# The residual of a mixture-of-experts layer kept in the accumulator banks, with the last norm read from there

## The edit

ScalarE copies each half of x2 into its bank (4 to 7) as it becomes ready, so that the experts' sum starts from x2; the first scatter then adds instead of opening the bank. The router, the ranks, the counts, the turned gates and the first gather use banks 0 to 3. The counts are copied to the on-chip memory. At the end nothing is added: tile 0's mean square is taken by VectorE's statistics from the banks, tile 1's by ScalarE's squares, and the scaled results are written from the banks, three halves by VectorE and one by ScalarE and GpSimd. The semaphores of the last weight loads are shared between experts.

```diff
-        FIRST = ((2, 0, 1), (3, 1, 2), (4, 2, 4), (5, 4, 6), (2, 6, KC))
+        FIRST = ((3, 0, 1), (2, 1, 2), (3, 2, 4), (2, 4, 6), (3, 6, KC))
...
@@ gpsimd
-            for t in range(TT):
-                pool.wait_ge(x3_ready, 2 * t + 2)
-                g.tensor_tensor(x_scaled[:, t, :], x3[:, t, 512:D], final_g[:, 512:D], ALU.mult).then_inc(x3_scaled, 1)
+            pool.wait_ge(y_scaled, 1)
+            g.tensor_tensor(y_final[:, 0, 512:D], y_final[:, 0, 512:D], final_g[:, 512:D], ALU.mult).then_inc(y_out_late, 1)
@@ scalar
+            def keep(n):
+                act.wait_ge(x2_ready, n + 1)
+                half = x[:, n // 2, n % 2 * 512:(n % 2 + 1) * 512]
+                s.activation(ps[:, 4 + n, :].rearrange("p (q r) -> p q r", r=W1_ROWS), chunks_in_order(half),
+                             ACT.Copy).then_inc(x_kept, 1)
             half_squares(0, 0)
             half_squares(0, 1)
             second_root(0)
+            keep(0)
+            keep(1)
             half_squares(1, 0)
+            keep(2)
             logits_out(0)
             half_squares(1, 1)
             second_root(1)
             logits_out(1)
+            keep(3)
...
-            for t in range(TT):
-                for half in range(2):
-                    act.wait_ge(x3_ready, 2 * t + half + 1)
...
+            def last_square(half):
+                act.wait_ge(moe_done, 3 + half)
+                s.activation(last_junk[:, half * 512:(half + 1) * 512], moe_ps(1, half), ACT.Square,
+                             accum_out=st(S_X3 + 2 + half)).then_inc(last_squares, 1)
+            last_square(0)
+            act.wait_ge(last_mean, 1)
+            s.activation(st(S_X3 + 1), st(S_X3 + 1), ACT.Sqrt, bias=eps[:, :]).then_inc(last_root, 1)
+            last_square(1)
+            act.wait_ge(last_squares, 2)
+            act.wait_ge(last_mean, 2)
+            s.activation(st(S_X3 + 3), st(S_X3 + 3), ACT.Sqrt, bias=st(S_X3 + 2), scale=1.0 / D).then_inc(last_root, 1)
+            act.wait_ge(last_scale, 1)
+            s.activation(y_final[:, 0, 512:D], moe_ps(0, 1), ACT.Copy, scale=st(S_X3 + 1)).then_inc(y_scaled, 1)
+            act.wait_ge(y_out, 3)
+            act.dma_start(out_d[:, 1, 512:D], y_final[:, 1, 512:D]).then_inc(stored, 16)
@@ vector
             one_hots(routes[:, 0, :])
+            v.tensor_copy(cnt_sb, ps[:, 2, 2 * EXPERTS:3 * EXPERTS]).then_inc(cnt_kept, 1)
...
-            def last_residual(t, half):
-                dve.wait_ge(moe_done, 2 * t + half + 1)
...
+            for half in range(2):
+                dve.wait_ge(moe_done, half + 1)
+                link(v.bn_stats(st(S_BN + 6 * half, 6), moe_ps(0, half)))
+            v.bn_aggr(st(S_MV, 2), st(S_BN, 12)).then_inc(last_aggr, 1)
+            dve.wait_ge(last_aggr, 1)
+            v.scalar_tensor_tensor(out=st(S_X3 + 1), in0=st(S_MV), scalar=st(S_MV), in1=st(S_MV + 1),
+                                   op0=ALU.mult, op1=ALU.add).then_inc(last_mean, 1)
+            dve.wait_ge(last_squares, 1)
+            v.tensor_scalar(st(S_X3 + 2), st(S_X3 + 2), 1.0 / D, EPS, ALU.mult, ALU.add).then_inc(last_mean, 1)
+            def scale_ready_for(t):
+                dve.wait_ge(last_root, t + 1)
+                v.reciprocal(st(S_X3 + 2 * t + 1), st(S_X3 + 2 * t + 1)).then_inc(last_scale, 1)
+                dve.wait_ge(last_scale, t + 1)
+            def final(t, half):
                 c = slice(half * 512, (half + 1) * 512)
+                v.scalar_tensor_tensor(out=y_final[:, t, c], in0=moe_ps(t, half), scalar=st(S_X3 + 2 * t + 1), in1=final_g[:, c],
                                        op0=ALU.mult, op1=ALU.mult).then_inc(y_out, 1)
+            scale_ready_for(0)
+            final(0, 0)
+            scale_ready_for(1)
+            final(1, 0)
+            final(1, 1)
@@ tensor
+                if n >= 2:
+                    pe.wait_ge(x2_feat, n - 1)          # second_turn, banks 0 and 1 by turns
...
-            mm(ps[:, 6, EXPERTS:2 * EXPERTS], before[:, :], chosen[:, 1, :], start=False, stop=True).then_inc(ranks_done, 1)
-            for t in range(TT):
-                last = mm(ps[:, 7, 0:EXPERTS], ones_bf[:, :], chosen[:, t, :], start=(t == 0), stop=(t == TT - 1))
-            last.then_inc(counts_done, 1)
+            mm(ps[:, 2, EXPERTS:2 * EXPERTS], before[:, :], chosen[:, 1, :], start=False, stop=True, skip_group_check=True)
+            mm(ps[:, 2, 2 * EXPERTS:3 * EXPERTS], ones_bf[:, :], chosen[:, 1, :], start=False, stop=True,
+               skip_group_check=True).then_inc(ranks_done, 1)
...
-                if bank in [b for b, _, _ in FIRST[:n]]:
-                    pe.wait_ge(first_ready, 1)
+                if n == 1:
+                    pe.wait_ge(cnt_kept, 1)
+                if n >= 2:
+                    pe.wait_ge(first_ready, n - 1)
...
-                    combine(0, opens=True)
+                    pe.wait_ge(x_kept, 4)
+                    combine(0)
```

More of the change, by code:

```diff
@@ L182, in hybrid_block_kernel @@
         extra = sb("extra", [P, 3, EXPERTS])
+        cnt_sb = extra[:, 2, :]
         spare = units(SPARE)
@@ L216, in hybrid_block_kernel @@
         final_g, b2_sb = late[:, 0, :], late[0:EXPERTS, 1, :]
-        x_scaled = late[:, 1, :].rearrange("p (t n) -> p t n", t=TT)
-        x3 = units(SLAB).rearrange("p (t d) -> p t d", t=TT)
+        y_final = units(SLAB).rearrange("p (t d) -> p t d", t=TT)
         rows_sb = sig.rearrange("p i s -> p (i s)")
@@ L293, in hybrid_block_kernel @@
         END = [(e,) + job for e in range(EXPERTS - 1 - IN_PAIRS, EXPERTS) for job in (FINE if e == EXPERTS - 1 else PAIRS)]
-        end_in = {job[:2]: sem(f"end_in{job[0]}_{job[1]}") for job in END if job[1] not in (0, 4, 8)}
+        end_in = {k: sem(f"end_in{k}") for k in sorted({job[1] for job in END}) if k not in (0, 4, 8)}
+        end_jobs = {(e, k): 16 * sum(1 for e2, k2, _ in END if k2 == k and e2 <= e) for e, k, _ in END if k in end_in}
         dve_step, act_step, pool_step = sem("dve_step"), sem("act_step"), sem("pool_step")
@@ L312, in hybrid_block_kernel @@
         half_square, half_mean, scale_ready = sem("half_square"), sem("half_mean"), sem("scale_ready")
+        x_kept, cnt_kept = sem("x_kept"), sem("cnt_kept")
         mixed_done, x2_ready, heads_mixed = sem("mixed_done"), sem("x2_ready"), sem("heads_mixed")
@@ L316, in hybrid_block_kernel @@
         gates_ready = sem("gates_ready")
-        ranks_done, counts_done, gates_turned, gates_t_ready = sem("ranks_done"), sem("counts_done"), sem("gates_turned"), sem("gates_t_ready")
+        ranks_done, gates_turned, gates_t_ready = sem("ranks_done"), sem("gates_turned"), sem("gates_t_ready")
         jobs_ready = sem("jobs_ready")
@@ L329, in hybrid_block_kernel @@
         last_squares, last_mean, last_root = sem("last_squares"), sem("last_mean"), sem("last_root")
-        last_scale, x3_scaled = sem("last_scale"), sem("x3_scaled")
+        last_scale, y_scaled, last_aggr = sem("last_scale"), sem("y_scaled"), sem("last_aggr")
         block = ctx.enter_context(nc.Block())
@@ L431, in _ @@
                 sp.wait_ge(units_used, used_by(e - 1, k + count - 1))
-                load(sp, e, k, count, k).then_inc(end_in[e, k] if (e, k) in end_in else main_in[k // 4], 16)
+                load(sp, e, k, count, k).then_inc(end_in[k] if k in end_in else main_in[k // 4], 16)
             sp.wait_ge(jobs_ready, 1)
@@ L445, in _ @@
                 sp.wait_ge(y_out, t + 1)
[L446 to L449, removed]
+                sp.dma_start(out_d[:, t, 0:512], y_final[:, t, 0:512]).then_inc(stored, 16)
+            sp.wait_ge(y_out_late, 1)
+            sp.dma_start(out_d[:, 0, 512:D], y_final[:, 0, 512:D]).then_inc(stored, 16)
             sp.wait_ge(stored, 16 * 2 * TT)
@@ L602, in logits_out @@
                 act.wait_ge(router_done, t + 1)
-                s.activation(logit_parts[:, t, :], ps[:, 4 + t, 0:P], ACT.Copy).then_inc(logits_split, 1)
+                s.activation(logit_parts[:, t, :], ps[:, 2 + t, 0:P], ACT.Copy).then_inc(logits_split, 1)
+            def keep(n):
[3 more added lines that the diff above has]
+                             ACT.Copy).then_inc(x_kept, 1)
             half_squares(0, 0)
@@ L831, in features @@
                 dve.wait_ge(x2_turned, n + 1)
-                turned_out(n, 4 * (n % 2), n // 2, ffn_g[:, 4 * (n % 2):4 * (n % 2) + 4]).then_inc(x2_feat, 1)
+                turned_out(n % 2, 4 * (n % 2), n // 2, ffn_g[:, 4 * (n % 2):4 * (n % 2) + 4]).then_inc(x2_feat, 1)
             def choose(t):
@@ L837, in choose @@
                 dve.wait_ge(scale_ready, t + 1)
-                link(v.scalar_tensor_tensor(out=logits[:, t, 0:EXPERTS], in0=ps[:, 2 + t, 0:EXPERTS],
+                link(v.scalar_tensor_tensor(out=logits[:, t, 0:EXPERTS], in0=ps[:, t, 0:EXPERTS],
                                             scalar=st(S_X2 + 2 * t + 1), in1=router_b[:, :], op0=ALU.mult, op1=ALU.add))
@@ L864, in _ @@
             for t in range(TT):
```

(61 more changed lines are left out.)

## What the kernel has to compute

```python
def rms_norm(x, g):
    y = x * lax.rsqrt(jnp.mean(x * x, axis=-1, keepdims=True) + 1e-5)
    return y * g

    x = x + jnp.concatenate([g_out, d_out], axis=-1) @ w_out   # x2 in this text
    x = x + moe(rms_norm(x, ffn_norm_g), router_w, router_b,   # x3 in this text
                w_mlp1, b_mlp1, w_mlp2, b_mlp2)
    return rms_norm(x, final_norm_g)
```

## Baseline

| what | value |
|---|---|
| time, median of 3 runs | 1037.53 us (1036.93 to 1037.65) |
| profiled execution: own time | 1038.52 us |
| profiled execution: span | 1036.6 us |
| mean granted TensorE clock | 0.985 |
| TensorE matmul (PE) busy | 992.2 us, 96% |
| VectorE (DVE) busy | 229.5 us, 22% |
| ScalarE (ACT) busy | 150.6 us, 15% |
| GpSimd (POOL) busy | 25.3 us, 2% |
| DMA queue of the weights (q1) | 422.08 MB, 96.5% of 16 engines |
| chain that ended last | PE 62%, DMA 35%, DVE 1% |

### Its profile

One profiled execution on the slowest core, in us unless ns is written; L12 is line 12 of the kernel. 1 busy time (PEld: TensorE's weight loads), 2 busy tenths in 40 slices (PEclk: granted clock), 3 DMA queues, 4 the chain that ended last, 5 costly groups with the idle time before them and its releaser, 6 DMA issues.

```text
span 1036.6 us, 11074 instructions
## 1 busy us (share of the span) xinstructions
PE 992.2 (96%) x4556; PEld 379.8 (37%) x4556; DVE 229.5 (22%) x621; ACT 150.6 (15%) x264; POOL 25.3 (2%) x29
## 2 busy tenths in 40 slices
PE   8999999999999999998999999999999999999896
PEld 6655433333333333333333333323333333333232
DVE  2082442222222221111122222201122222111013
ACT  2051210111111111110111110101111011111113
POOL 1600000000000000000000000000000000000000
PEclk9999999999999999999999999999998999999998
DMA  9998699999999999999999999999999999999993
GB/s 342 368 425 363 222 344 403 429 422 430 413 432 430 431 434 427 431 415 431 427 436 432 426 437 432 425 437 432 425 440 430 424 429 435 424 427 429 429 425 159
DMA packets 25517, 423.81 MB, mean 409 GB/s; under 512 B 3089, under 2 KB 3986, under 8 KB 5938
## 3 DMA queue, kind: packets, MB, share of 16 engines
q1 hardware_dynamic: 24386, 422.08, 96.5%
q10 hardware_dynamic: 1104, 1.32, 0.4%
HBM read 422.34 MB, written 1.05 MB: 408 GB/s over the span
## 4 chain that ended last, share of the span: by engine, by line
PE 62%; DMA 35%; DVE 1%; issue 1%; SPq 0%; ACT 0%; DVEq 0%; ACTq 0%
DMA ring<-in_w_mlp 34%; PE ps L1295 32%; PE ps L1316 11%; PE ps L1344 3%; PE ps L1079 3%; PE ps L1155 3%; PE ps L1251 3%; PE ps L1035 2%; PE ps L1069 1%; PE ps L1139 1%; DMA ring<-in_w_in 1%; PE ps L1178 1%; PE ps L1060 1%; PE ps L1269 0%; PE ps L1243 0%
## 5 line engine op out<-in xcount | busy, mean ns | idle before, releaser
L1295 PE MATMUL ps<-ring,v_sb 128*64 128x512 f32 x2040 | 459.7, 605 | 27.2 <-DMA ring<-in_w_mlp 27.2
L1295 PEld LDWEIGHTS ps<-ring,v_sb 128*64 128x64 f32 x2040 | 152.6, 139 | 314.7 <-issue 299.2
L1316 PE MATMUL ps<-ring,v_sb 128*64 128x512 f32 x1024 | 226.8, 595 | 1.3
L969 DVE COPY pick_now<-pick 96x64 bf16 (+1 forms) x31 | 5.9, 192 | 625.0 <-PE ps L1295 625.0
L1316 PEld LDWEIGHTS ps<-ring,v_sb 128*64 128x64 f32 x1024 | 70.7, 137 | 136.8 <-issue 127.9
L620 ACT ACTIVATE feat_t<-feat_t 128x512 f32<-128x512 f32 x32 | 20.1, 629 | 458.1 <-DVE feat_t L915 458.1
L1344 PE MATMUL ps<-y_sb,scatter 64*128 64x512 f32 x256 | 63.6, 615 | 0.0
L1251 PE MATMUL ps<-x_sb,hot 128*64 128x512 f32 x248 | 60.0, 604 | 0.0
L626 ACT ACTIVATE y_sb<-ps 128x512 f32<-128x512 f32 x32 | 19.1, 598 | 230.0 <-PE ps L1316 230.0
L620 ACT ACT_TABLE_LOAD x32 | 41.1, 1283 | 17.0 <-DVE n_extra L957 16.5
L1035 PE MATMUL ps<-ident,feat_t 128*128 128x128 f32 x252 | 39.3, 280 | 1.4 <-DVE feat_t L920 1.2
(11 more groups left out here) (193 smaller groups left out, 446.5 us busy)
## 6 DMA issues: line engine op xcount, KB each, us to landing
ring<-in_w_mlp SPq DMA_DIRECT2D x67, 4096.0 KB, 20.3
ring<-in_w_mlp SPq DMA_DIRECT2D x39, 2048.0 KB, 18.9
ring<-in_w_mlp SPq DMA_DIRECT2D x37, 1024.0 KB, 9.8
ring<-in_w_in SPq DMA_DIRECT2D x4, 2048.0 KB, 17.1
ring<-in_w_out_heads SPq DMA_DIRECT2D x1, 2048.0 KB, 23.3
ring<-in_w_out_gate SPq DMA_DIRECT2D x2, 1024.0 KB, 9.1
ring<-in_w_in SPq DMA_DIRECT2D x1, 1024.0 KB, 10.6
x_sb<-in_x_rows SPq DMA_DIRECT2D x2, 512.0 KB, 11.3
```

The costliest lines, as they stand in the source:

```text
L1295: last = mm(up_ps[64 * j:64 * j + 64, i, :], gathered_t[:, k, :], up_cols(weights, i, j), start=False, stop=(k == U1 - 1))
L1316: last = mm(y_ps[64 * j:64 * j + 64, :], act_t[:, 2 * i + b, 64 * j2:64 * j2 + 64], units(unit)[:, at + 512 * j:at + 512 * j + 512], start ...
```

## A guess before measuring

The weights' queue, busy 96.5% of the span, was taken to bound most of it, then the tail: 5.85 us against 6.72, a gain of 0.9 less 0.1 us for the router, gave 0.8: 1036.7 us, range 1034.9 to 1038.2.

## Timing with the edit

Run time stayed within half a per cent, down by 0.2%.

| | before | after |
|---|---|---|
| time, median of 15 runs | 1037.53 us (1036.49 to 1038.84) | 1035.25 us (1034.30 to 1037.43) |
| profiled span | 1036.6 us | 1033.9 us |
| mean granted TensorE clock | 0.985 | 0.985 |
| PE busy | 992.2 us | 993.8 us |
| DVE busy | 229.5 us | 227.3 us |

The ratio of the runs is 0.998, with a 95% interval of 0.9973 to 0.9988: the medians differ by 2.28 us, 0.22%.

The account below looks back on a forecast made before the run.

Parts of the forecast that it names:

- the sum: Tail, first ready bank to last store's issue: 1.5 + 1.1 + 0.85 + 0.5 + 1.9 = 5.85 us, against 6.72 us before.
- the charge for the router: Router stage: 0.1 us taken off the tail's gain of 0.9 us, leaving 0.8 us.
- In the router 0 to 0.2 us.: Router stage: four added ScalarE copies, the waits of the bank moves and a copy of the counts cost 0 to 0.2 us.
- the strongest way to the other side: Router copies miss their gaps, delay squares and logits 0.8 us each; weights wait, 3.2 us more: 1040.0 us; chance of slower 0.09.
- a delay there would pass through to the end: Router stage: a delay holds back the release of ring space for the expert weights, so it reaches the kernel's end.
- After the last weights only the tail counts: Kernel's end: only the stretch from first ready bank to last store's issue counts, 6.72 us before the change.
- The first two terms: Tail: two statistics passes over a bank, 1.5 us, then four small steps (aggregate, mean, root, reciprocal), about 1.1 us.
- The next two: Tail: one scaling pass beside the other tile's square, 0.85 us, then that tile's root and reciprocal, 0.5 us.
- The last term: Tail: two more scaling passes, 0.75 us each or up to 1.52 us beside GpSimd's multiply; 1.9 us with half that disturbance.
- the 0.4 us that stood for it: Tail: the part of the 1.9 us for the last two scaling passes that charged half of GpSimd's disturbance.

## Review

### Why the prediction was right in direction, and too small

The measured time, 1035.25 us, lies near the fast edge of the range 1034.9 to 1038.2 us, and the kernel was faster as forecast. But the forecast was 1036.7 us, a gain of 0.8 us, most likely within 0.2%; the gain was 2.28 us, 0.22%, whose interval (0.12% to 0.27%) reaches to both sides of that bound. The place of the gain, the tail, was right; its size was not. Of the 1.5 us that were missed, about 0.76 us lay outside the sum, 0.67 us were terms of the tail that were too large, and 0.1 us was the charge for the router.

**The main cause, shown.** The gain is made in the tail behind the last scatter: from its start to the end of the span it takes 9.2 us in place of 11.5. With the tail of before put back on the changed kernel, it took 11.5 us again, and the time was that of before (ratio 1.0002, 0.9993 to 1.0011). The tail is shorter because the first store leaves 2.5 us earlier (4.49 against 7.01 us behind the scatter), so that the 1 MB of output starts to flow while other halves are still being scaled. With all four stores held until VectorE's halves were done, the last store left only 0.1 us later than with the change, and the end came 1.3 us later in the trace. So of the 2.3 us, 1.3 us hang on the early departure, and 1.0 us is left when the stores go together as before. This split is read from single traces; the time of that kernel, 0.9991 of that before (0.9981 to 1.0001), is too coarse for it.

**"In the router 0 to 0.2 us."** This was the price of ScalarE's four copies of x2 into the banks and of the new waits. It was nothing: the first gather of the experts' tokens starts at 124.42 us, against 124.46 before. The size of the copies was wrong, 1.04 us each where a square's 0.63 us had been taken; they read with a stride and write to a bank, and which of the two costs it was not run. ScalarE's idle gaps of 4.02 and 1.83 us held them all the same. So the strongest way to the other side, copies that hold the router back, did not come about. That a delay there would pass through to the end was read from the weights' queue, busy for 96.5% of the span; the chain that ended last gives the weights 35% and TensorE 62%, and as no run delayed the router, this step stays open.

**"After the last weights only the tail counts, from the first ready bank to the last store's issue."** This step failed: the path runs over the first store, not the last. From the last store's issue to the end of the span it took 3.62 us before and 2.86 us after, so 0.76 us of the gain lay outside the sum. Before, the four issues fell between 1032.11 and 1032.98 us and the span ended 4.5 us behind the first. So it did in the changed kernel with the old tail, and with its own tail but the stores held together (4.5 us each), whichever queues issued them. With the stores spread, pauses of the transfers come on top: 4.7 us with the change, with about 0.2 us of pause, and 5.3 us with all squares on ScalarE, with about 0.75 us. So the 2.5 us by which the first issue moved became 2.3 us at the end. The Trainium skill, "DMA: Bandwidth & Descriptors", section "Issuing engines are not separate DMA queues", says that transfers from different engines run on the same 16 DMA engines and interleave. The traces agree as far as the total goes: three stores from one queue and one from another, or two and two, took the same 4.5 us.

**"1.5 + 1.1 + 0.85 + 0.5 + 1.9 = 5.85 us" for the tail's engines.** From the first pass over a bank to the last issue it was 5.18 us (1025.86 to 1031.04). The first two terms were right: the two statistics passes took 1.43 us, and the four small steps behind them 1.10 us (1027.32 to 1028.42). The next two, a scaling pass beside the other tile's square and then that tile's root and reciprocal, were 0.5 us too large: the square started at 1028.03, beside the first tile's reciprocal, and the two terms of 1.35 us took 0.85 us together (1028.42 to 1029.27). The last term, two more scaling passes, charged half of a disturbance by GpSimd, and there was none: the two passes took 1.41 us beside the multiply. VectorE was then done at 1030.68 us, and the last issue (1031.04) waited for GpSimd's multiply (1029.74 to 1031.00). The scaling by ScalarE that feeds it began 3.07 us behind the first pass, where the prediction had about 3.9 us, because that square and root came earlier.

**Why the disturbance went away.** A scaling pass whose two inputs lie in on-chip memory took 1.52 us before beside GpSimd's multiply, and 0.75 us alone. When the changed kernel's last two passes read x2 from on-chip memory in place of a bank, the one that met the multiply took 1.75 us, and ended 0.54 us behind the multiply, as the one before had (0.55 us). With a bank as input the two that met it took 0.74 and 0.75 us. The Trainium skill, "SBUF — State Buffer", section "Who interferes with whom", says that a VectorE instruction with two inputs in that memory contends with a GpSimd instruction that reads it, and one with at most one such input, outside VectorE's two-port modes, does not. The traces agree on both sides of that rule, and the rule would have struck from the sum the 0.4 us that stood for it.

**What of the gain is the missing adds, and what the statistics.** With x2 kept in the banks but all squares left on ScalarE, the tail took 9.9 us: 1.6 of the 2.3 us were there. The other 0.7 us come with VectorE's statistics for one tile beside ScalarE's squares for the other. Part of that may be an earlier start: the statistics begin 1.16 us behind the scatter's start, while ScalarE with all the squares, held by a table load of 1.28 us and a one-column root, began the first one 1.97 us behind it. How much that is, and how the 1.6 us divide between the adds, the undisturbed pass and the early departure, was not run apart. The last scatter's start varied by 1.3 us between the profiled executions of the kernel before, the changed one and its four variants, with no link to what was changed; the 0.4 us by which the profiled spans differ more than the tails are of that kind.

### What to carry to other kernels

When a kernel ends by writing its output, sum the tail to the end of the last transfer, not to the last issue: here the end was the first store's issue, plus 4.5 us for the whole 1 MB, plus each pause for a half that came late (0.2 us with the change, 0.75 us with all squares on ScalarE). A sum that already holds the residual can save more than the add: here a scaling pass with a bank in place of one of its two on-chip inputs was not held up by GpSimd (0.74 against 1.52 us). When work moves into an earlier stage, look for the idle gaps there first: copies that took two thirds longer than priced still cost nothing here.

### What the hardware showed that was not expected

- A ScalarE copy from on-chip memory into a bank, 128x512 f32 with a strided input, took 1.04 us each (the median of four); a copy of that size out of a bank without the stride took 0.60 us (L638 in the page after).
- VectorE's statistics of a bank, 128x512 f32, took 1.43 us for two, the same as two scaling passes (1.41 us).
- The four stores, 1 MB in all, ran at about 380 GB/s, before the change with the first bytes about 0.8 us behind the first issue (1032.11 to 1032.9) and the end of the span about 0.8 us behind the last bytes (1035.8 to 1036.6).
